# One 96-row score product per latent-attention head in place of a 64-row and a shared 32-row product

### What does this kernel compute?

```python
def _mixer_mla(b, q_norm_g, w_uq, kv_norm_g, w_ukv, pos):
    B, S, _ = b.shape
    c_q, c_kv, k_rope = jnp.split(b, [MLA_Q_RANK, MLA_Q_RANK + MLA_KV_RANK], axis=-1)
    q = (_rms_norm(c_q, q_norm_g) @ w_uq).reshape(B, S, MLA_HEADS, MLA_NOPE + MLA_ROPE)
    kv = (_rms_norm(c_kv, kv_norm_g) @ w_ukv).reshape(B, S, MLA_HEADS, MLA_NOPE + MLA_V)
    cos, sin = _rope_angles(pos, MLA_ROPE)
    q = jnp.concatenate([q[..., :MLA_NOPE], _apply_rope(q[..., MLA_NOPE:], cos, sin)], axis=-1)
    k_r = _apply_rope(k_rope[:, :, None, :], cos, sin)
    k = jnp.concatenate([kv[..., :MLA_NOPE], jnp.broadcast_to(k_r, (B, S, MLA_HEADS, MLA_ROPE))], axis=-1)
    v = kv[..., MLA_NOPE:]
    return _dense_attention(q, k, v, (MLA_NOPE + MLA_ROPE) ** -0.5)
# S = 512, MLA_HEADS = 4, MLA_NOPE = 64, MLA_ROPE = 32, MLA_V = 64, MLA_Q_RANK = 256, MLA_KV_RANK = 128
```

### What does the change do?

Each latent head gets its own query tile and its own key tile, of 96 rows: 64 plain features and, on rows 64 to 95, 32 rotary ones. The query projection makes four 96-row tiles (before: three 128-row tiles), the key projection four 64-row tiles (before: two 128-row tiles); the value projection stays. ScalarE evicts 28 tiles in a layer (before: 25), and copies the rotated key, which is now made once on rows 64 to 95, into the four key tiles. There are four query rotations on 32 rows each (before: one on 128 rows), each with its matmul and its three VectorE operations. A latent step does two 96-row products.

```diff
...
 CONV_TILE = (4, 5, 6, 7, 0, 1, 2, 3, 8, 9, 10, 11)
-M2_STEPS = 114
+M2_STEPS = 120
 H0 = 4
...
+        z = np.zeros((D, 64), np.float32)
         pairs(d[:, :256])
...
         pairs(heads(cc[:, :256]))
-        pairs(np.concatenate([cc[:, 256:384]] + 4 * [b[:, 384:416]], 1))
+        pairs(np.concatenate([cc[:, 256:384], z, b[:, 384:416], z[:, :32]], 1))
         token_major(np.concatenate([a[:, 384:], cc[:, 384:]], 1))
...
         up_kv = np.concatenate([ukv[0, :, :, :64].reshape(P, 256), ukv[0, :, :, 64:].reshape(P, 256)], 1)
-        flat, turning = uq[..., :64].reshape(2, P, 2, P).transpose(2, 0, 1, 3).reshape(4, P, P), uq[..., 64:].reshape(2, P, P)
-        put(np.concatenate([flat, turning]), up_kv.reshape(P, 8, 64).transpose(1, 0, 2))
+        put(uq.transpose(2, 0, 1, 3).reshape(8, P, 96), up_kv.reshape(P, 8, 64).transpose(1, 0, 2))
         w = i["w_out_2"][l].reshape(4, 4, 64, D)
...
 LAST = [2 * t_ + 1 if t_ < 8 else t_ + 8 for t_ in range(NTURN)]
-EVICTS = 25
-PART_COUNT = {c_: 8 for c_ in range(2, 9)} | {9: 2, 10: 1, 11: 1, 12: 0, 13: 2}
-PER_STEP = [4, 4, 3, 3, 2] + [2] * 12 + [3, 3, 2] * 2 + [2, 0, 1, 1, 0, 2] + [0] * 11
+EVICTS = 28
+PART_COUNT = {c_: 8 for c_ in range(2, 9)} | {9: 2, 10: 2, 11: 1, 12: 1, 13: 2}
+PER_STEP = [4, 4, 3, 3, 2] + [2] * 12 + [3, 3, 2] * 2 + [2, 0, 2, 1, 1, 0, 2] + [0] * 10
 ALL_PARTS = [(c_, i_) for c_ in range(2, 14) for i_ in range(PART_COUNT[c_])]
...
             15: ((6, 0),), 17: ((6, 1),), 19: ((7, 0),), 20: ((7, 1),), 22: ((8, 0),), 23: ((8, 1),)}
-EVICT_AT |= {24: ((9, 0), (9, 1)), 26: ((10, 0),), 27: ((11, 0), (11, 1)), 29: ((13, 0), (13, 1))}
-BANK_FREE = {10: (19, None), 11: (21, 20), 13: (None, 23)}
+EVICT_AT |= {u_: ((c_, 0), (c_, 1)) for u_, c_ in ((24, 9), (26, 10), (27, 11), (28, 12), (30, 13))}
 SPLIT_STEP = {0: 3, 3: 4, 6: 5, 10: 6, 14: 7, 18: 8, 21: 9, 26: 10, 31: 11}
...
 AX_SQ_AT, AX_SUM_AT, AX_ROOT_AT, AX_NORM_AT = {5: 0, 6: 1, 8: 2}, {6: 0, 8: 1, 10: 2}, {7: 0, 9: 1, 11: 2}, {8: 0, 10: 1, 12: 2}
-SWAP_AT, ROTATE_AT = {5: 0, 7: 1, 9: 2, 11: 3, 27: 4}, {6: 0, 8: 1, 10: 2, 12: 3, 28: 4}
-ROTATED, LATENT = 5, 5
+SWAP_AT, ROTATE_AT = {5: 0, 7: 1, 9: 2, 11: 3, 25: 4, 26: 5, 27: 6, 28: 7}, {6: 0, 8: 1, 10: 2, 12: 3, 26: 4, 27: 5, 28: 6, 29: 7}
 SUB_SUM_AT, SUB_ROOT_AT, SUB_NORM_AT = {12: 0, 20: 1}, {13: 0, 21: 1}, {14: 0, 22: 1}
...
             if kind == "mla":
-                r = slice(64 * i, 64 * i + 64)
-                return slot(MQ + p)[r, :], slot(MK + p)[r, :]
+                return slot(MQ + 2 * p + i)[0:96, :], slot(MK + 2 * p + i)[0:96, :]
             r = slice(64 * i, 64 * i + 64)
...
-        def rotary(p, i):
-
-            r = slice(32 * (2 * p + i), 32 * (2 * p + i) + 32)
-            return slot(MQ + 2)[r, :], slot(KR)[r, :]
-
         def value(kind, p, i, j):
...
-            return slot(AQ + o) if o < 3 else slot(KR) if o == 3 else slot(MQ + 2)
+            return slot(AQ + o) if o < 3 else slot(KR) if o == 3 else slot(MQ + o - 4)
...
-                    q("evicted", EVICTS, BANK_FREE[c][b] if c in BANK_FREE else b + 1 if c == 2 else 2 * (c - 1) + b + 1)
+                    q("evicted", EVICTS, b + 1 if c == 2 else 2 * (c - 1) + b + 1)
...
                         bank_free(c, m)
+                    width = 96 if c == 4 and m else P
                     for k in (2 * (i % 4), 2 * (i % 4) + 1):
-                        col = slice(k * P, k * P + P)
-                        mm = three(gb[:, m, :], wh[:, c % 2, m, col], wl[:, c % 2, m, col], *x_of(k), k == 0, k == KT - 1)
+                        col = slice(k * P, k * P + width)
+                        mm = three(gb[0:width, m, :], wh[:, c % 2, m, col], wl[:, c % 2, m, col], *x_of(k), k == 0, k == KT - 1)
                     if i % 4 == 3:
...
                         bank_free(c, m)
-                        tiles = (0, 1) if c < 11 else (2,)
+                        tiles, width = ((0, 1), 96) if c < 11 else ((2,), 64)
                         for k, f in enumerate(tiles):
-                            at_ = (2 * (2 * (c - 9) + m) + k if c < 11 else m) * P
-                            col, half = slice(at_, at_ + P), 0 if c < 11 else 1
-                            mm = three(gb[:, m, :], wh[:, 1, half, col], wl[:, 1, half, col], *lat(f), k == 0, k == len(tiles) - 1)
-                        mm.then_inc(half_done if c == 10 else S("lat_done"), 1)
+                            at_ = (2 * (2 * (c - 9) + m) + k if c < 11 else 2 * (c - 11) + m) * width
+                            col, half = slice(at_, at_ + width), 0 if c < 11 else 1
+                            mm = three(gb[0:width, m, :], wh[:, 1, half, col], wl[:, 1, half, col], *lat(f), k == 0, k == len(tiles) - 1)
+                        mm.then_inc(half_done if (c, m) == (10, 1) else S("lat_done"), 1)
...
                         q("evicted", EVICTS, EVICTS)
-                        q("rotated", ROTATED, 5)
+                        q("rotated", 8, 4 + 2 * (p + 1))
+                        q("kr_copied", 4, 4)
                     k0, k1 = keys(kind, qt)
...
                         mm = pe.matmul(gb[:, score_banks(s) + i, 0:(k1 - k0) * P], lhs[:, qt * P:(qt + 1) * P], rhs[:, k0 * P:k1 * P],
-                                       start=True, stop=kind != "mla")
-                    if kind == "mla":
-                        for i in range(2):
-                            lhs, rhs = rotary(p, i)
-                            mm = pe.matmul(gb[:, score_banks(s) + i, :], lhs[:, qt * P:(qt + 1) * P], rhs, start=False, stop=True)
+                                       start=True, stop=True)
                     mm.then_inc(S("s_done"), 1)
...
                     q("ax_sq", 3, f + 1)
-                    q("rotated", ROTATED, f + 1)
+                    q("rotated", 8, f + 1)
                     pe.matmul(misc, BLK64, ax_tmp(f), start=True, stop=True).then_inc(S("ax_sum"), 1)
...
                     if f == 0:
-                        q("rotated", ROTATED, 4)
+                        q("rotated", 8, 4)
                     else:
...
+                    R = slice(64, 96)
                     if o < 3:
...
                         q("ax_rt", 3, 3)
+                    elif o == 4:
+                        q("evicted", EVICTS, 20)
+                        q("ml_rt", 2, 2)
                     else:
-                        q("evicted", EVICTS, 21)
-                        q("ml_rt", 2, 2)
+                        q("evicted", EVICTS, 20 if o == 5 else 22)
+                        q("rotated", 8, o)
                     pe.sem_inc(S("pe_waited"), 1)
...
                     else:
-                        mm = pe.matmul(misc, SWAP32, rope_rows(o), start=True, stop=True)
+                        mm = pe.matmul(misc[R, :], SWAP32[R, 64:96], rope_rows(o)[R, :], start=True, stop=True)
                     mm.then_inc(S("rope_swapped"), 1)
...
                             act.wait_ge(chunk_done, c0 + 10)
-                        elif c == 10:
+                        elif (c, b) == (10, 1):
                             act.wait_ge(half_done, c0 + 10)
                         else:
-                            q("lat_done", LATENT, b + (1 if c == 9 else 3))
+                            q("lat_done", 8, 2 * (c - 9) + b + (1 if c < 11 else 0))
                     src = gb[:, 2 * (c == 1) + b, :]
-                    if c == 11:
+                    if c in (11, 12):
                         q("s_done", NS, 16)
...
                     elif c == 4:
-                        ins = act.copy(slot(KR if b else AK), src)
+                        ins = act.copy(slot(KR)[64:96, :], src[64:96, :]) if b else act.copy(slot(AK), src)
                     elif c == 6:
...
                     elif c in (9, 10):
-                        ins = act.mul(slot(MQ + 2 * (c - 9) + b), src, SCALE["mla"])
-                    elif c == 11:
-                        ins = act.copy(slot(MK + b), src)
+                        ins = act.mul(slot(MQ + 2 * (c - 9) + b)[0:96, :], src[0:96, :], SCALE["mla"])
+                    elif c in (11, 12):
+                        ins = act.copy(slot(MK + 2 * (c - 11) + b)[0:64, :], src[0:64, :])
                     else:
...
                             act.copy(part(LAT_HI + f), slot(CQ + f)).then_inc(S("ml_hi"), 1)
+                    if 17 <= u < 21:
+                        q("rotated", 8, 4)
+                        q("s_done", NS, 16)
+                        act.copy(slot(MK + u - 17)[64:96, :], slot(KR)[64:96, :]).then_inc(S("kr_copied"), 1)
                     if u == 25:
...
                 def rotate(o):
-                    x = rope_rows(o)
+                    r = slice(64, 96) if o >= 3 else slice(0, P)
+                    x = rope_rows(o)[r, :]
                     cos, sin = (2, 3) if o >= 3 else (0, 1)
-                    tmp, tmp2 = rinv[:, :], xf[:, 1, :]
-                    q("rope_swapped", ROTATED, o + 1)
+                    tmp, tmp2 = rinv[r, :], xf[r, 1, :]
```

(7 more changed lines are left out.)

### What does the profiler show before the change?

One profiled execution on the slowest core, in us unless ns is written; L12 is line 12 of the kernel. 1 busy time (PEld: TensorE's weight loads), 2 busy tenths in 40 slices (PEclk: granted clock), 3 DMA queues, 4 the chain that ended last, 5 costly groups with the idle time before them and its releaser, 6 DMA issues.

```text
span 3466.1 us, 46913 instructions
## 1 busy us (share of the span) xinstructions
PE 3338.3 (96%) x17496; PEld 2760.7 (80%) x17496; DVE 1787.2 (52%) x2538; ACT 1399.9 (40%) x2137; POOL 12.7 (0%) x13
## 2 busy tenths in 40 slices
PE   7999999999999999999999999999999999999997
PEld 6898888888788888888866778888888876688886
DVE  6573566537766534333586553335333567563335
ACT  5323344326544324222467442224222456642224
POOL 0000000000000000000000000000000000000000
PEclk9999999999999999999999999999999999999998
DMA  3110232222222222223211122222222211022223
GB/s 133 66 31 31 87 100 96 97 92 92 91 97 97 97 93 97 97 97 96 83 43 39 43 79 97 97 97 89 97 97 97 75 61 45 26 80 96 95 98 101
DMA packets 87432, 287.82 MB, mean 83 GB/s; under 512 B 9712, under 2 KB 11760, under 8 KB 86768
## 3 DMA queue, kind: packets, MB, share of 16 engines
q1 hardware_dynamic: 87136, 284.03, 24.6%
q0 software_dynamic: 144, 1.71, 0.1%
HBM read 283.61 MB, written 2.10 MB: 82 GB/s over the span
## 4 chain that ended last, share of the span: by engine, by line
PE 84%; DVE 9%; ACT 3%; issue 3%; DMA 1%; DVEq 0%; ACTq 0%; SPq 0%
PE gb L588 24%; PE gb L589 24%; PE gb L590 24%; PE gb L1256 2%; DVE wl L2038 2%; PE pm L1293 1%; PE pm L1273 1%; DVE rinv L2068 1%; DMA wst<-in_weights 1%; ACT wh L1417 1%; DVE work_a L2671 1%; DVE h L2054 1%; DVE xl L2092 0%; ACT work_a L1912 0%; DVE sq L2721 0%
## 5 line engine op out<-in xcount | busy, mean ns | idle before, releaser
L588 PE MATMUL gb<-xh,wh 128*128 128x512 f32 (+1 forms) x3168 | 1193.0, 377 | 51.9 <-DVE xl L2092 27.1
L589 PE MATMUL gb<-xl,wh 128*128 128x512 f32 (+1 forms) x3168 | 1170.6, 369 | 0.0
L590 PE MATMUL gb<-xh,wl 128*128 128x512 f32 (+1 forms) x3168 | 1170.2, 369 | 0.0
L2038 DVE TENSOR_TENSOR wl<-wst,wh 128x1024 fp32r<-128x1024 f32 (+2 forms) x584 | 643.4, 1115 | 439.2 <-ACT wh L1417 433.1
L1417 ACT CAST wh<-wst 128x1024 fp32r<-128x1024 f32 (+2 forms) x584 | 552.3, 960 | 594.5 <-DMA wst<-in_weights 594.0
L588 PEld LDWEIGHTS gb<-xh,wh 128*128 128x128 f32 x3168 | 607.5, 192 | 187.5 <-issue 54.4
L589 PEld LDWEIGHTS gb<-xl,wh 128*128 128x128 f32 x3168 | 608.2, 192 | 98.1 <-issue 4.8
L590 PEld LDWEIGHTS gb<-xh,wl 128*128 128x128 f32 x3168 | 607.7, 192 | 98.5
L588 PE MATMUL gb<-hid,wh 128*128 128x512 f32 (+1 forms) x1268 | 467.4, 369 | 2.0 <-DVE wl L2038 1.2
L590 PE MATMUL gb<-hid,wl 128*128 128x512 f32 (+1 forms) x1268 | 463.8, 366 | 0.0
L589 PE MATMUL gb<-hid,wh 128*128 128x512 f32 (+1 forms) x1268 | 463.7, 366 | 0.0
(11 more groups left out here) (402 smaller groups left out, 2950.5 us busy)
## 6 DMA issues: line engine op xcount, KB each, us to landing
wst<-in_weights SPq DMA_DIRECT2D x408, 512.0 KB, 3.3
wst<-in_weights SPq DMA_DIRECT2D x86, 384.0 KB, 2.9
wst<-in_weights SPq DMA_DIRECT2D x84, 320.0 KB, 2.9
h<-in_x_t SPq DMA_DIRECT2D x2, 1024.0 KB, 6.0
out_t<-h SPq DMA_DIRECT2D x8, 256.0 KB, 2.2
tab<-in_first SPq DMA_DIRECT2D x1, 1984.0 KB, 14.9
tab<-in_second POOLq DMA_DIRECT2D x1, 1666.0 KB, 7.4
wst<-in_weights SPq DMA_DIRECT2D x6, 256.0 KB, 2.6
```

Source lines behind the costliest of these rows:

```text
L588: pe.matmul(dst, w_hi, x_hi, start=start, stop=False)
L589: pe.matmul(dst, w_hi, x_lo, start=False, stop=False)
L590: return pe.matmul(dst, w_lo, x_hi, start=False, stop=stop)
L2038: dve.tensor_tensor(wl[:, s, m, a], wst[:, s, m, a], f32(wh[:, s, m, a]), ALU.subtract).then_inc(lo_split, 1)
```

### How long did it take before?

| what | value |
|---|---|
| time, median of 3 | 3470.41 us (3467.89 to 3470.51) |
| profiled execution | 3467.89 us, span 3466.1 us |
| granted TensorE clock, mean | 0.986 |
| PE busy | 3338.3 us (96%), 17496 matmuls |
| VectorE busy | 1787.2 us (52%) |
| ScalarE busy | 1399.9 us (40%) |
| chain that ended last, by engine | PE 84%, DVE 9%, ACT 3%, issue 3%, DMA 1% |

### What was predicted before the run?

It took TensorE to bound the latent steps, TensorE and VectorE in turn the window steps. Twice 6.2 us added a layer, less 1.3 us saved, made 11 us: 3481.5 us; predicted 3481 us, between 3474 and 3489 us.

### What happened to the run time?

The edit cost 0.62% of the run time.

The changed kernel takes 3491.67 us (median of 6, 3483.6 to 3497.22) against 3470.46 us (median of 6, 3467.66 to 3473.3): ratio 1.0062, 95% interval 1.0048 to 1.0076, 21.2 us slower. The profiled execution has a span of 3489.1 us at a mean granted TensorE clock of 0.983; before it was 3466.1 us at 0.986. In single executions of the changed kernel the clock went from 0.979 to 0.985, in those of the kernel before from 0.984 to 0.987.

A forecast was written before the change was run, and what follows sets the result against it.

The forecast's parts named there:

- The added work in the window steps: Window steps, per layer: 12 projection matmuls and three swaps on TensorE, three rotations on VectorE, partly overlapping; 6.2 us more.
- The four copies of the rotated key in the axial steps: Axial steps, ScalarE: four added copies, which TensorE's projections should hide.
- The saving in the latent steps: Latent steps' scores: two 96-row products 2.04 us against 2.12 us, 0.08 us saved a step, 1.3 us over 16 steps.
- the sum itself: Whole kernel: twice the 6.2 us added per layer, less 1.3 us saved, is 11 us slower, 3481.5 us.
- The strongest way to the other side: Latent steps: two 96-row products take only one pair's 1.06 us, saving 17 us against 12 us added; time 3465.5 us.
- The range: Whole kernel's time: between 3474 and 3489 us around 3481 us; slower by over 0.2% with chance 0.81.

### Why was the prediction right in its direction and too low in its size?

The main cause: each layer gets four rotations of the query instead of one, and on VectorE a rotation of 32 rows costs as much as one of 128 rows (0.68 us an operation). In the window steps the others now wait longer for VectorE (ScalarE 12.3 us a layer, 6.2 us before), these steps take 7.6 us more a layer, and the kernel with its longer pauses of TensorE runs more often at the lower clock. With three of the four rotations left out, and all else of the change in place, the kernel took 3474.75 us against 3471.76 us before; with them, 3491.67 us against 3470.46 us: 3.0 us more without them and 21.2 us with them. So about 18 of the 21 us come with those three rotations. Their work alone is 3.9 us a layer, 7.7 us; the rest, some 10 us, goes with the lower clock.

Point by point:

- **The added work in the window steps** was forecast at 6.2 us a layer, from 5.8 us on TensorE and 5.8 us on VectorE that would mostly overlap. It was 7.6 us (30.04 to 37.65 us at full clock). The terms of this part were right and the overlap was somewhat worse. TensorE's busy time there grew by 5.9 us and VectorE's by 6.6 us; one rotation had been put at 1.93 us, while its three operations before run from 1893.02 to 1895.03 us, 2.01 us. The four copies of the rotated key in the axial steps cost nothing, as forecast (58.70 us against 58.78 us). All swaps go through one PSUM bank, so a swap, its rotation and the next swap follow one another, and splits of 1.2 us each stand in the same queue on VectorE. The three rotations carry 3.9 us of it, 2.8 us by VectorE's operations (found by narrowing them to 16 columns) and 1.0 us by their matmuls. Taking out 12 projection matmuls of 0.23 us a layer, as many as the change adds, gave back 1.2 us. The rest, about 2.5 us, was not taken apart.
- **The saving in the latent steps** was forecast at 0.08 us a step, 0.65 us a layer. It was 0.40 us in the steady steps (4.16 to 3.76 us), 2.1 us over seven steps. The forecast was right that two 64-row matmuls run side by side and two 96-row ones don't, but it took the 1.02 us from the start of a full-array matmul to its end as its cost. The two instructions start 0.43 us apart, and the last ends some 0.16 us after the next could start: four of them, for two 96-row products, take 1.72 us in the chain. The Trainium skill, TensorE: Matmul & The Clock Gate, section Back-to-back issue gap, gives N / 2.4 + 2.5 ns as the isolated gap of one matmul at the full clock, which is 216 ns for 512 columns; as an estimate from that figure, the 0.43 us measured here for an instruction is the length of two such gaps.
- **The two errors cancel, by luck.** The window steps grew by 1.4 us a layer more than forecast, and the latent steps shrank by 1.4 us more. Window and latent steps together came to 5.5 us a layer, and 6.2 - 0.65 = 5.5 us was forecast. Of the work alone the kernel would be 11.1 us slower, and the forecast was 11 us.
- **The step that failed is the sum itself, which had no term for the clock.** It added work and took the clock as it was. Measured were 21.2 us in one set of executions and 17.5 us in another, 6 to 10 us more than the 11.1 us of work. The variants lost less beyond their work: against the kernel before, with one rotation 3.0 us for 3.7 us of work by the rows, with VectorE's operations of three rotations narrowed to 16 columns 6.7 us for 5.7 us, with 24 more matmuls in the kernel before 9.4 us for 8.2 us, and with 12 of the added matmuls left out 10.9 us for 8.6 us. The last shows that the lost clock does not hang on the rotations alone: any of these cuts in the window steps gave back much of it.
- **Where the clock was lost.** In traced layers of the changed program, padded or not, the window steps took 37.7 us at full clock in four of eight layers, and 39.3 to 43.4 us at a clock of 0.91 to 0.80 in the other four; in the latter the clock fell to its lower level (1.2 of 2.4 GHz), where the drop was longest for about 17 us, which costs 5.7 us. One execution had both cases in its two layers. In eight traced layers of the kernel before, of it with 24 more matmuls, and of the changed one with one rotation or with narrowed ones, the window steps ran at full clock every time. Where the drop begins TensorE had been busy for 3.0 of 5 us, with VectorE busy for 4.7 us; but the same instructions with the same pauses stood in another execution at a clock of 1.00. The Trainium skill, same page, section What's actually happening, says of this clock that "the default state is throttled, and activity releases the throttle"; the traces agree in part: the fall to 0.50 follows a stretch with pauses, though not every time, and the clock stood at 0.50 in three rows of 5 us in which TensorE was busy all the time.
- **What stays open.** The four layers that had no drop in their window steps had a lower clock in the differential steps instead (0.93 over 103.1 us against 0.97 to 0.98 over 100.1 to 101.9 us), about 2.5 us each. The instructions there are the same as in the kernels with one rotation or with narrowed ones, whose four traced layers didn't show it. In the first layer these steps even run ahead of the rotations, so the rotations can't have caused that loss there. Moving the second layer by 1.7 or 3.4 us, with scores of latent steps done twice, did not recover clock; with 1.7 us both layers dropped, the first of them ahead of the added matmuls. The changed kernel with half of the query contraction left out had both losses in its first layer and neither in its second. So the drop differs between executions and layers that run the same instructions. What decides it was not shown, and with one trace for each kernel the two losses can't be weighed exactly.
- **The strongest way to the other side** (two 96-row products in 1.06 us, time 3465.5 us) didn't come about: they take 1.72 us.
- **The range** of 3474 to 3489 us was too narrow at its upper end by 2.7 us. It stood on the sum of work with a few us to each side, and had no room for a lower clock.

### What carries over to other kernels?

Price an operation on VectorE by its free size (0.68 us for 512 columns on 32 rows and on 128): a 128-row tile cut into four tiles of 32 rows costs four times as much there. In this kernel, packing the four heads' small parts into one 128-row tile was worth its extra matmuls. When a change adds pauses to TensorE, a sum of work at full clock can come out too low (here 11.1 us of work for 17.5 to 21.2 us measured): widen the range upwards for a lost clock, and compare the granted clock of the same stretch in several layers or traces. For a stream of matmuls take start-to-start distances, not the time from a start to an end.

### What did the runs show of the hardware that was not expected?

- The same instructions took 37.69 us in one layer and 43.39 us in the other of one execution, at a granted clock of 1.00 and 0.80.
- Two 96-row float32 products of 512 columns take 1.72 us, only 0.66 us more than a pair of 64-row ones that run side by side (1.06 us).
- TensorE was busy for 3.0 of 5 us in the same instructions of two executions; in one the clock fell to 0.50 from there on, in the other it stayed at 1.00.
- 24 plain matmuls more in a layer, about 4 us, lost no clock in the window steps and cost 9.4 us in all; with three rotations more, 3.9 us a layer of mostly VectorE time, the kernel became about 18 us slower.
